# Stick-breaking attention by pairs of neighbouring keys in a fused two-layer decoder trunk

## The diff under test

A unit of attention is now 256 keys, split by parity of the position: k is stored, and v projected, so that a block of 128 holds the even keys of 256 and the next the odd ones. Two steps make one unit. Scores and their exponential E (even) and O (odd) are made as before, one half a step, with the mask as one constant for each parity and a granularity of 256 queries at the diagonal. VectorE then clamps both halves at once, turns O into (1 + E)·O, and adds E, which gives (1 + E)(1 + O) - 1 in a buffer of its own; one ln(1 + ·) of it is the sum for both keys. The triangular products and exp(-S) are made once for a unit; one VectorE product multiplies both halves by exp(-S), in place. The clamp is 3.58e9, not 2.35e17.

ScalarE makes both score exponentials of a unit before the weights' exponential of the unit before; the product follows a step later; there are three buffers of exponentials (each twice as large), one for exp(-S), and three x tiles (`NXR`), not four. During tile 0's attention the projections 4 to 15 of tile 1 (`inb`) are made, ahead of its projections 0 to 3. The matrices of ones for the norms are replaced by one, with the factor in the scale of the logarithm, and PE waits for fewer constants at the start.

```diff
+UBASE = [n // 2 for n in SBASE]
+
+
+def unit(i, u):
+
+
 
     J = i % 4
-    p, r = divmod(n, 4 * (J + 1))
-    kt = 4 * J + 3 - r
-    return p, kt, max(kt - 4 * J, 0) * 128, r == 0, kt == 0
+    p, r = divmod(u, 2 * (J + 1))
+    kb = 2 * J + 1 - r
+    return p, kb, max(kb - 2 * J, 0) * 256, r == 0, kb == 0
...
+INB_ORDER = [list(range(16)) for i in range(8)]
+INB_ORDER[1] = list(range(4, 16)) + list(range(4))
+INB_POS = [{g: n + 1 for n, g in enumerate(o)} for o in INB_ORDER]
...
     def slot_steps(i, n, fill=()):
         add("sa", i, n)
+        if n % 2:
+            add("cl", i, n)
+        else:
+            add("mu", i, n)
         for f in fill:
             add(*f)
-        add("mu", i, n)
-        if n >= 2 and slot(i, n - 2)[4]:
-            add("ao", i, slot(i, n - 2)[0])
+        if n % 2 and n >= 5 and unit(i, n // 2 - 2)[4]:
+            add("ao", i, unit(i, n // 2 - 2)[0])
...
-                add("sb", a, done_s)
...
-    for n in range(18):
+    for n in range(20):
         slot_steps(0, n)
         if n < 16:
-            add("sb", 0, n)
             while k < 17 + n + 1 and k < 31:
                 add("cv", 0, k)
                 k += 1
-        if n < 8:
-            add("n1q", 1, n)
-        elif n == 8:
+        if n < 4:
+            add("n1q", 1, 2 * n)
+            add("n1q", 1, 2 * n + 1)
+        elif n == 4:
             add("n1m", 1)
             add("n1r", 1)
-        elif n < 17:
-            add("n1s", 1, n - 9)
+            for m in range(8):
+                add("n1s", 1, m)
+        elif 6 <= n < 18:
+            add("inb", 1, n - 2)
+            add("ev", 1, n - 2)
...
-NXR = 4
+NXR = 3
...
-    ee = [alloc("e%d" % k, [128, 2, 512], BF16) for k in range(3)]
-    sp = [alloc("sp%d" % k, [128, 2, 512], F16) for k in range(2)]
-    ff = [alloc("f%d" % k, [128, 2, 512], BF16) for k in range(2)]
+    ee = [alloc("e%d" % k, [128, 2, 2, 512], BF16) for k in range(3)]
+    sp_at = off[0]
+    mm = [alloc("mm%d" % k, [128, 2, 512], BF16) for k in range(2)]
+    sp = [alloc("sp%d" % k, [128, 2, 512], F16, at=sp_at + 2048 * k) for k in range(2)]
+    ff = alloc("f", [128, 2, 512], BF16)
...
-    maskq = cb[:, 128:256]
-    on1024 = cb[:, 256:384]
-    on512 = cb[:, 384:512]
-    on256 = cb[:, 512:640]
+    maskk = [cb[:, 129:385], cb[:, 128:384]]
+    ones = cb[:, 386:514]
...
+                        by_key = hT1[:, :, 256 * (j // 2):256 * (j // 2) + 256].rearrange("p k (n t) -> p k t n", t=2)
                         for kk in range(8):
-                            ins = e.matmul(ps[:, b, 0:256], lhsT=hT1[:, kk, 128 * j:128 * j + 128],
+                            ins = e.matmul(ps[:, b, 0:256], lhsT=by_key[:, kk, j % 2],
                                            rhs=wt[:, 256 * kk:256 * kk + 256], start=kk == 0, stop=kk == 7)
...
                 elif k == "sa":
                     n = s[2]
-                    g = SBASE[i] + n
+                    u = n // 2
+                    par = n % 2
+                    g = UBASE[i] + u
                     if n < NSLOT[i]:
-                        p, kt, c0, _, _ = slot(i, n)
+                        p, kb, c0, _, _ = unit(i, u)
+                        kt = 2 * kb + par
                         if n == 0:
                             e.wait_ge(sm["ev"], 16 * i + 16)
                         free(("z", i, n))
-                        diag = kt >= 4 * (i % 4)
+                        diag = kb >= 2 * (i % 4)
                         for h in range(2):
                             ins = e.matmul(ps[:, h, c0:512], lhsT=kT[64 * h:64 * h + 64, p, 128 * kt:128 * kt + 128],
                                            rhs=q[64 * h:64 * h + 64, p, c0:512], start=True, stop=not diag,
                                            skip_group_check=True)
                         if diag:
                             for h in range(2):
-                                ins = e.matmul(ps[:, h, c0:c0 + 128], lhsT=maskq, rhs=ident, start=False, stop=True,
+                                ins = e.matmul(ps[:, h, c0:c0 + 256], lhsT=ident, rhs=maskk[par], start=False, stop=True,
                                                skip_group_check=True)
                         ins.then_inc(sm["z"], 1)
-                    if 2 <= n and not slot(i, n - 2)[4]:
-                        _, _, c0, _, _ = slot(i, n - 2)
+                    if par == 0 and 2 <= u <= NSLOT[i] // 2 and not unit(i, u - 2)[4]:
+                        c0 = unit(i, u - 2)[2]
                         e.wait_ge(sm["e2"], g - 1)
                         for h in range(2):
                             ins = e.matmul(ps[:, 2 + h, c0:512], lhsT=upper, rhs=sp[(g - 2) % 2][:, h, c0:512],
                                            start=False, stop=False, skip_group_check=True)
                         ins.then_inc(sm["sr"], 1)
-                    if 1 <= n <= NSLOT[i]:
-                        _, _, c0, first, last = slot(i, n - 1)
+                    if par == 1 and 1 <= u <= NSLOT[i] // 2:
+                        _, _, c0, first, last = unit(i, u - 1)
                         if first:
-                            free(("su", i, n - 1))
+                            free(("su", i, u - 1))
                         e.wait_ge(sm["ln"], g)
                         for h in range(2):
                             ins = e.matmul(ps[:, 2 + h, c0:512], lhsT=tri, rhs=sp[(g - 1) % 2][:, h, c0:512],
                                            start=first, stop=last, skip_group_check=True)
                         ins.then_inc(sm["su"], 1)
-                    if n >= 2:
-                        p, kt, c0, first, last = slot(i, n - 2)
+                    if par == 1 and u >= 2:
+                        p, kb, c0, first, last = unit(i, u - 2)
                         if first:
-                            free(("av", i, n - 2))
+                            free(("av", i, u - 2))
                         e.wait_ge(sm["mu"], g - 1)
-                        for h in range(2):
-                            hd = 2 * p + h
-                            ins = e.matmul(ps[64 * h:64 * h + 64, 4, c0:512], lhsT=v[:, kt, 64 * hd:64 * hd + 64],
-                                           rhs=ff[(g - 2) % 2][:, h, c0:512], start=first, stop=last, skip_group_check=True)
+                        for t in range(2):
+                            for h in range(2):
+                                hd = 2 * p + h
+                                ins = e.matmul(ps[64 * h:64 * h + 64, 4, c0:512],
+                                               lhsT=v[:, 2 * kb + t, 64 * hd:64 * hd + 64],
+                                               rhs=ee[(g - 2) % 3][:, t, h, c0:512], start=first and t == 0,
+                                               stop=last and t == 1, skip_group_check=True)
                         ins.then_inc(sm["av"], 1)
...
-                        e.activation(out=kT[:, g - 4, 512 * J:512 * J + 512], in_=ps[:, b, :],
+                        e.activation(out=kT[:, g - 4, 512 * J:512 * J + 512].rearrange("p (b t n) -> p b t n", b=2, t=2),
+                                     in_=ps[:, b, :].rearrange("p (b n t) -> p b t n", b=2, t=2),
                                      func=AF.Copy).then_inc(sm["ev"], 1)
...
+                    table(EXP)
                     if n < NSLOT[i]:
-                        _, _, c0, _, _ = slot(i, n)
-                        table(EXP)
-                        e.wait_ge(sm["z"], g + 1)
-                        if g >= 3:
-                            e.wait_ge(sm["mu"], g - 2)
-                        e.activation(out=ee[g % 3][:, :, c0:512], in_=ps[:, 0:2, c0:512], func=AF.Exp).then_inc(sm["e1"], 1)
-                    if 1 <= n <= NSLOT[i]:
-                        _, _, c0, _, _ = slot(i, n - 1)
-                        table(EXP)
+                        c0 = unit(i, u)[2]
+                        e.wait_ge(sm["z"], SBASE[i] + n + 1)
+                        e.wait_ge(sm["av"], max(g - 2, 0))
+                        e.activation(out=ee[g % 3][:, par, :, c0:512], in_=ps[:, 0:2, c0:512],
+                                     func=AF.Exp).then_inc(sm["e1"], 1)
+                    if par == 0 and 1 <= u <= NSLOT[i] // 2:
+                        c0 = unit(i, u - 1)[2]
+                        e.wait_ge(sm["mp"], g)
+                        e.activation(out=sp[(g - 1) % 2][:, :, c0:512], in_=mm[(g - 1) % 2][:, :, c0:512], func=AF.Ln,
+                                     bias=1.0).then_inc(sm["ln"], 1)
+                    if par == 1 and 1 <= u <= NSLOT[i] // 2:
+                        c0 = unit(i, u - 1)[2]
                         e.wait_ge(sm["su"], g)
-                        e.wait_ge(sm["av"], max(g - 2, 0))
-                        e.activation(out=ff[(g - 1) % 2][:, :, c0:512], in_=ps[:, 2:4, c0:512], func=AF.Exp,
+                        e.wait_ge(sm["mu"], g - 1)
+                        e.activation(out=ff[:, :, c0:512], in_=ps[:, 2:4, c0:512], func=AF.Exp,
```

(116 more changed lines are left out.)

46 lines of the change are left out of this document (23 added, 23 removed).

## The program it belongs to

```python
z = jnp.einsum("bhqd,bhkd->bhqk", qb, kb).astype(jnp.float32) * scale
mask = s_pos < t_pos
log_1m_beta = jnp.where(mask, -jax.nn.softplus(z), 0.0)
log_beta = -jax.nn.softplus(-z)
log_a = log_beta + lax.cumsum(log_1m_beta, axis=3, reverse=True) - log_1m_beta
a = jnp.where(mask, jnp.exp(log_a), 0.0)
outs.append(jnp.einsum("bhqk,bhkd->bhqd", a.astype(vb.dtype), vb))
```

## Baseline

| | |
|---|---|
| median of 3 runs | 2437.09 us (2377.55 to 2504.88) |
| profiled execution, its own time | 2378.37 us |
| span of its slowest core | 2376.8 us (all cores 2356.4 to 2376.8) |
| granted TensorE clock, mean over the cores | 0.926 to 0.932 |
| busy, slowest core: TensorE, VectorE, ScalarE, GpSimd | 2021.1, 1573.8, 1526.9, 472.2 us |
| chain of waits: TensorE, ScalarE, VectorE, issue | 50%, 20%, 13%, 13% |

### One profiled run, no edit

The page is one execution under the profiler, slowest core; times in us unless marked ns, Lnnn a source line. Parts: engine busy times, 40 slices in busy tenths (PEclk is TensorE's granted clock), DMA queues, the critical chain, the costliest instruction groups (busy, mean ns, idle before and its releaser), DMA issues.

```text
span 2376.8 us, 37695 instructions; the slowest of 8 cores (2356.4 to 2376.8 us)
## 1 busy us (share of the span) xinstructions
PE 2021.1 (85%) x9560; PEld 814.6 (34%) x9560; DVE 1573.8 (66%) x2422; ACT 1526.9 (64%) x2189; POOL 472.2 (20%) x497
## 2 busy tenths in 40 slices
PE   2769878988789988799888988899778998889898
PEld 1325332443224422234433533334222342223343
DVE  1757776588644878555886677758875487754583
ACT  1454775557776688894445467665768659889351
POOL 0010341012310023300241022211231101221032
PEclk9769998999899988899999999999998999889899
DMA  8628987744456434366676533344222351112443
GB/s 199 153 54 181 222 170 165 211 124 125 99 138 177 146 98 116 84 165 190 158 168 164 182 107 98 101 139 170 89 68 86 102 195 65 59 37 68 142 142 116
DMA packets 107052, 313.24 MB, mean 132 GB/s; under 512 B 12320, under 2 KB 13344, under 8 KB 106272
## 3 DMA queue, kind: packets, MB, share of 16 engines
q1 hardware_dynamic: 95904, 261.54, 34.2%
q0 software_dynamic: 10944, 49.29, 13.8%
HBM read 318.64 MB, written 66.06 MB: 162 GB/s over the span
## 4 chain that ended last, share of the span: by engine, by line
PE 50%; ACT 20%; DVE 13%; issue 13%; DMA 2%; POOL 1%; ACTq 1%; DVEq 0%; SPq 0%; POOLq 0%
PE ps L870 13%; PE ps L883 8%; PE ps L741 5%; PE ps L851 5%; ACT e L1001 4%; ACT sp L1016 4%; PE ps L730 4%; ACT L900 3%; PE ps L799 3%; ACT f L1007 3%; DVE acc L1234 3%; PE ps L790 2%; DVE e L1202 2%; PE ps L778 2%; DVE f L1211 2%
## 5 line engine op out<-in xcount | busy, mean ns | idle before, releaser
L870 PE MATMUL ps<-hT,W 128*128 128x512 bf16 x2816 | 680.1, 396 | 99.7 <-DVE G L1279 70.6
L870 PEld LDWEIGHTS ps<-hT,W 128*128 128x128 bf16 x2816 | 270.4, 101 | 467.1 <-issue 200.1
L1001 ACT ACTIVATE e<-ps 128x1024 bf16<-128x1024 f32 (+2 forms) x320 | 285.4, 892 | 160.6 <-PE ps L783 83.1
L1016 ACT ACTIVATE sp<-e 128x1024 f16<-128x1024 bf16 (+2 forms) x320 | 297.2, 929 | 141.8 <-DVE e L1202 132.2
L1202 DVE TENSOR_SCALAR e<-e 128x1024 bf16<-128x1024 bf16 (+2 forms) x320 | 171.4, 536 | 297.3 <-ACT e L1001 296.9
L1234 DVE SCALAR_TENSOR_TENSOR acc<-hc,pv,acc 128x512 f32<-128x512 f32 x480 | 365.2, 800 | 0.1
L883 PE MATMUL ps<-actb,W 128*128 128x512 bf16 x1408 | 354.7, 395 | 0.9 <-POOL actb L646 0.9
L1007 ACT ACTIVATE f<-ps 128x1024 bf16<-128x1024 f32 (+2 forms) x320 | 286.1, 894 | 30.6 <-PE ps L799 28.7
L1211 DVE TENSOR_TENSOR f<-e,f 128x1024 bf16<-128x1024 bf16 (+2 forms) x320 | 216.2, 676 | 107.7 <-ACT f L1007 105.1
L646 POOL TENSOR_TENSOR actb<-G,V 128x1024 bf16<-128x1024 f32 x88 | 208.0, 2381 | 328.2 <-ACT G L1102 325.9
L799 PE MATMUL ps<-sp,chs 128*128 128x512 f16 (+3 forms) x640 | 183.3, 370 | 86.6 <-ACT sp L1016 85.4
(11 more groups left out here) (108 smaller groups left out, 2082.1 us busy)
## 6 DMA issues: line engine op xcount, KB each, us to landing
W<-wb SPq DMA_DIRECT2D x252, 512.0 KB, 3.7
W<-wb SPq DMA_DIRECT2D x112, 352.0 KB, 3.1
xr<-xs SPq DMA_DIRECT2D x96, 256.0 KB, 3.6
W<-w POOLq DMA_DIRECT2D x36, 512.0 KB, 10.0
xr<-x SPq DMA_DIRECT2D x72, 256.0 KB, 4.5
wb<-W SPq DMA_DIRECT2D x36, 512.0 KB, 9.8
wb<-w POOLq DMA_DIRECT2D x36, 512.0 KB, 7.2
xs<-X SPq DMA_DIRECT2D x32, 256.0 KB, 5.0
```

What stands on the lines that cost most here:

```text
L870: ins = e.matmul(ps[:, b, :], lhsT=wt[:, 256 * kk + c:256 * kk + c + 128], rhs=hT2[:, kk, :], start=kk == 0, stop=kk == 7)
L1001: e.activation(out=ee[g % 3][:, :, c0:512], in_=ps[:, 0:2, c0:512], func=AF.Exp).then_inc(sm["e1"], 1)
L1016: e.activation(out=sp[g % 2][:, :, c0:512], in_=ee[g % 3][:, :, c0:512], func=AF.Ln, bias=1.0).then_inc(sm["ln"], 1)
```

## On the chip

New time over old: 1.0394, so slower.

The kernel became slower. The median is 2474.57 us (4 runs), beside 2407.56 us for the kernel before in the same comparison, where some runs of both were disturbed; undisturbed runs compared with undisturbed runs give a ratio of 1.0394 (95% interval 1.0361 to 1.0427), some 94 us more. The prediction was 2300 us.

What follows compares the result with a forecast made beforehand. TensorE was taken as the main bound, busy 2021 us of 2377 and 50% of the chain of waits, with VectorE limiting most up-projections. 2377 - 70 + 40 - 35 - 12 = 2300 us, between 2230 and 2375 in 8 cases of 10.

Steps and rivals of the forecast that it cites:

- The amounts of work: Whole kernel: ScalarE loses about 265 us, TensorE net 133; VectorE's total goes from 1574 to about 1864 us.
- the price of VectorE's work: Up-projections: 1.9 us more VectorE work a pair costs about 40 us; standing before ScalarE's exponentials half as often returns 35.
- its term for the down-projections: Down-projections follow TensorE: 14 pairs in a heavy tile save about 12 us, the seven tiles together about 70.
- The stage up to the first up-projection: First tile's attention leaves TensorE room and takes in 12 projections of the next tile: 12 us less.
- the rival explanation: Pair's chain from exponentials to logarithm: its length costs; shortening it returns at least a third of 160 x 1.2 us.
- the strongest way to the other side: Up-projections: longer VectorE chain delays emptying of banks, TensorE waits, kernel near 2430 us; slower by over 2% had 0.11.
- the 82 us forecast for them: Gains forecast outside VectorE's cost: about 70 us in the down-projections and 12 in the first tile's attention.

## Looking back

### Why the prediction was wrong

The main cause of the loss is VectorE's extra work. It was busy 263 us longer (1573.8 to 1836.9 us), and that was on the path though the engine had been idle for a third of the time. When the kernel before was given VectorE operations whose results nobody reads, and nothing else, so that it was busy 243 us longer, it went 6.15% slower, more than the change itself (3.94%). When the changed kernel's clamp and product were cut to 64 of 512 queries, which took 197 us off VectorE, its time fell by 144 us and lay 2.3% below that of the kernel before.

Step by step:

- The amounts of work were forecast well on two engines. ScalarE's two merged operations and the score exponential together fell by 264 us, as forecast (265); its busy time fell by 231, since the records of neighbouring instructions overlap less. VectorE's rose by 263 us for 290: its attention work by 233, and the convolution branch's taps, which the change doesn't touch, by 29. The new product took 193.2 us for 188, the sum 104.3 for 115, the last product 200.0 for 210; the clamp was forecast at 165 us and took 123.5. TensorE's work fell by 86 us, not 133: matmuls of the same form took longer on average (the up-projection's 396 ns, then 408). With VectorE's work cut short it fell by 125, so most of the missing part is lower clock.
- The step that failed is the price of VectorE's work. The prediction charged it in the up-projections only, 40 us, and gave 35 back there because VectorE would stand in front of ScalarE's exponentials half as often: a net 5. In the down-projections it charged nothing. VectorE did wait less for ScalarE, 137 us for 402 ahead of clamp and last product, and that gave nothing back that shows: the up-projections took 56 us more. VectorE serves two masters in one order. Behind a pair's clamp, product and sum (0.69, 1.22 and 0.69 us) stand the feed-forward convolution's taps that free the three banks of the projections. They started 1.97 us after ScalarE's copy on average, where it had been 0.86, and TensorE waited 171 us for their banks (120.3 and 50.3), where it had waited 87 (70.6 and 16.1). Its wait for the last product grew as well, from 18 to 55 us. The operations that nobody reads put a microsecond of VectorE's busy time at 0.60 us (146 of 243), the cut ones at 0.73 us (144 of 197, with a shorter chain as well), all stages together. By these, 263 us cost something like 160 to 190 us, an estimate; the prediction had charged a net 5.
- The largest single miss of the sum is its term for the down-projections, forecast to gain 70 us. They took 25 us more. It is the same step: the cut operations gave back 71 us in the up-projections and 64 in the down-projections, the added ones cost 75 and 63. With VectorE's work cut short the down-projections took 40 us less than before, with 66 us of extra VectorE work still in the kernel, so there was a gain to be had; whether it would have been 70 wasn't measured. Those beside which tiles 1 and 5 attend grew by 40 us (181 to 221), where 11 of the convolution branch's 31 taps, on two channel blocks each, stand as well. In the first of them, core 5, busy time by engine (TensorE, weight loads, VectorE, ScalarE, GpSimd), granted clock and DMA, before and after, reads:

```profile
342.00:432.00 90.00, 76.92 (x359) 27.82 (x359) 56.42 (x91) 63.08 (x77) 23.43 (x27) 0.96 0.73 175
```

```profile
348.00:460.00 112.00, 78.69 (x327) 27.75 (x328) 73.69 (x92) 49.91 (x57) 23.89 (x25) 0.85 0.62 142
```

  VectorE is busy for 73.7 us of 112, so here it isn't full. Taken over both stages and six cores, 38 of the 40 us are idle time of TensorE (26 us, then 64). 27 of these 38 are longer waits for the ending of the convolution branch, which begins when its last tap is made: TensorE waited 26 us for its squares on GpSimd, where it had been 6, and 6 us for the taps themselves, where it had been none. Another 7 are for the last product. TensorE's busy time didn't fall, although the window above has 32 fewer matmuls: the granted clock went from 0.96 to 0.85, so more of them ran at 1.2 and fewer at 2.4 GHz. With VectorE's work cut short these stages still took 12 us more than before. How much of the 40 us is the new order of the steps, and how much the clock, was not measured.
- The stage up to the first up-projection, where the first tile's attention takes in projections of the next tile, gained 8 us for a forecast 12: that step held.
- Two costs were not in the sum. One x tile fewer cost the kernel before 0.37%, about 9 us, when it alone was changed. And the chain from a pair's exponentials to its logarithm is one long VectorE operation longer: with the sum ahead of the product, with the same VectorE operations, the changed kernel took 2447 us, about 26 us less. That is the rival explanation; it holds for about a quarter of the loss.
- The prediction named this outcome as the strongest way to the other side: TensorE waiting for VectorE's emptying of the banks, with the kernel near 2430 us. It is what came, in part: the bank waits are 84 of the 175 us that TensorE was idle longer. A loss of over 2% had got a chance of 0.11.

With VectorE's cost taken as 160 to 190 us and a loss of 94 us, the savings on the other engines were worth some 65 to 95 us, near the 82 us forecast for them; this is an estimate, no run measures the savings alone. Of the 16 us between the windows, 5 are seen with three x tiles alone. With VectorE's work cut short 14 of the 16 are still there, so most of the rest isn't VectorE's work; its cause was not looked for.

The Trainium skill, "VectorE: DVE Perf Modes", section "The perf-mode tier table", gives 693 ns for a `tensor_scalar` and 1224 ns for a `tensor_tensor` on 2048 bf16 elements in SBUF. The trace agrees: 0.69 us for the clamp and 1.22 us for the last product of a full pair, when nothing disturbs them.

### What to carry to other kernels

Idle time of an engine that works in order isn't room by itself. Before moving work to it, list what stands behind the new operations in its order and who waits for that, in every stage; here a microsecond more on VectorE, idle for 34% of the time, cost 0.6 to 0.7 us. A test before the change is written: put operations of the planned length, with an output nobody reads, at the planned place of the old kernel.

### What the runs showed of the hardware

VectorE's operations on SBUF stretch when they meet GpSimd's products and squares. In the changed kernel the last product of a full pair took 1.22 us in most cases, but 3.37 us at 902.48 us on core 5, beside two of GpSimd's products for `actb`:

```profile
902.48 3.37 DVE L1250 TENSOR_TENSOR e<-e,f 128x2048 bf16<-128x2048 bf16 x1
```

```profile
899.67 5.10 POOL L667 TENSOR_TENSOR actb<-G,V 128x1024 bf16<-128x1024 f32 x2 [5.15 <-ACT G L1132]
```

The convolution branch's accumulating taps, whose operands all lie in SBUF, show it best, as nothing in them was changed. On core 5 after, 363 of 480 met none of GpSimd's elementwise operations, and none of these took more than 751 ns. The other 117 took 1238 ns on average and up to 2859. The clamp, with one input in SBUF, stretched too: 0.69 us for a full pair alone, up to 2.53 beside GpSimd. The feed-forward taps, which read PSUM, stayed between 0.73 and 0.75 us whether GpSimd worked or not. The Trainium skill, "GPSIMD Engine Reference", section "1. Specifications", says that GpSimd's SBUF interfaces are shared with VectorE, with contention for VectorE's instructions with two SBUF inputs and for those in a 2-port mode; the trace agrees for the two inputs.

From before to after, the mean of these 480 taps went from 800 to 866 ns, 29 us in all. VectorE's load isn't the reason: with clamp and product cut short, and 197 us less of it, the taps still took 870 ns, and with 243 us more of it in the kernel before, 824 ns.

```profile
L1275 DVE SCALAR_TENSOR_TENSOR acc<-hc,pv,acc 128x512 f32<-128x512 f32 x480 | 396.6, 870 | 0.0
```

What changed with the order of the steps is how often the two meet: 95 taps before, 117 after, and 117 with the operations cut short.
